# Two of the four latent query sets of the next pair projected at the end of the latent unit, instead of in the forgetting unit after it

## The chip, the cores and the metric

One Trainium2 chip, all 8 cores. Each core runs the same program on its own half of the query blocks of one batch row (4 rows, 2 halves); the cores do not talk to each other. The metric is the device time in microseconds (us) of the slowest core for one execution.

## The reference, cut to what matters

A decoder layer with two attention branches that run side by side on the same normalised input `u`: a latent branch (queries and keys are expanded from small latent rows, plus rotary parts) and a forgetting branch (plain heads, with a learned decay added to the logits). Each has 16 heads of 64 value columns; the outputs are gated, projected, merged and normalised.

```python
u = rmsnorm(h, pre_norm_g[l]);  proj = u @ w_in[l]
(cq, ckv, k_pe_raw, z_mla, fq, fk, fv, f_logit, z_fox, gate_a, gate_b) = jnp.split(proj, ...)
q  = rmsnorm(cq,  mla_q_norm_g[l])  @ w_uq[l]     # per head: 64 plain + 32 rotary columns
kv = rmsnorm(ckv, mla_kv_norm_g[l]) @ w_ukv[l]    # per head: 64 key + 64 value columns
q_m = concat([q_nope, rope(q_pe, pos)]);  k_m = concat([k_nope, rope(k_pe_raw, pos)])
o_mla = causal_block_attention(q_m, k_m, v_mla, MLA_SCALE)
y_mla = (o_mla * silu(z_mla)) @ w_br_mla[l]
o_fox = causal_block_attention(fq, fk, fv, FOX_SCALE, cumsum(log_sigmoid(f_logit + b)))
y_fox = (o_fox * silu(z_fox)) @ w_br_fox[l]
h = h + rmsnorm((sigmoid(gate_a) * y_mla + sigmoid(gate_b) * y_fox) @ w_out[l], post_norm_g[l])
```

## The kernel before

A core holds 33 key blocks of 128 tokens and owns 16 query blocks, which it treats as four query sets M = 0 to 3 of 512 queries. A preamble normalises and transposes the input and makes the latent rows. Then come 16 attention units, two for each pair of heads: the latent unit of pair 0, the forgetting unit of pair 0, the latent unit of pair 1, and so on (`UNITS`). After them the branch projections, the merge and the output follow.

**A unit** sweeps 8 (query set, head) combinations in the order of `SETS`: (2,0), (1,0), (2,1), (1,1), (0,0), (3,0), (0,1), (3,1). Query sets 2 and 1 are therefore done for both heads in the first half of the unit. A sweep has 4M+3 score groups, so a unit has 72. Each group is 1024 columns of score matmuls (line 628) into one of two PSUM tiles `ST`, one exponential of ScalarE over 128x1024 (line 803) into one of four tiles `PTR`, a mask of GpSimd on diagonal groups (line 1216), and 1024 columns of value matmuls (line 645) into an accumulator `OP`, issued three groups later (`LAG`). Two accumulators alternate between sweeps. When a sweep ends, VectorE normalises it (lines 973 to 981: transpose, reciprocal, transpose, product) and frees the accumulator; GpSimd then applies the gate (line 1249).

**Filler.** Between the groups TensorE does the projections that a later sweep needs. There are two PSUM banks `PJ` for them, used in turn; a projection starts only when the copy out of the projection before the last has freed its bank (`freed`, in `tensor_proj`, line 540 on). Latent projections are short for TensorE and not for VectorE:

- latent keys (line 563): 1 matmul of 512 columns, then 2 casts of 64x512 (line 836);
- latent values (line 567): 4 matmuls of 128 columns, then 1 cast;
- latent queries (line 571): two uses of a bank, each 2 matmuls of 512 columns; the first is followed by 2 casts (line 836), the second by 2 products with the rotary table (line 953);
- gates (line 557): 8 matmuls of 512 columns, a tanh on ScalarE (line 745), then 1 product on VectorE (line 927);
- forgetting keys, values and queries (lines 577, 582, 586): 8 times as many matmul columns as the latent keys and values, with the same copies.

The key blocks are in four classes c = 0 to 3 (c = 0 has 9 blocks, the others 8), and class c of queries is query set c. The filler of a latent unit is the forgetting keys and values of classes 0 to 2, then their queries and gates. The filler of a forgetting unit is class 3 of the same pair and then, class by class, all keys, values, queries and gates of the next latent pair.

**What sets the order.** `attention_plan` writes one list before any engine's program is made, and TensorE, ScalarE, VectorE, GpSimd and SyncE each walk it in order. After score group number `done` of a unit, filler is placed until the unit's share `total * done / 69` is reached. Each matmul counts its columns, each copy a fixed number of columns more (`COPY_COLS`: key 3300, value 2000, query 3300 per bank use, gate 1640), and each normalisation 5600 (`NORM_COLS`). Weights are loaded by GpSimd's queue: `pool_weights` for the forgetting projections, `pool_latent_weights` (line 1179 on) and `pool_gate_weights` for the latent ones. The latent weights of pair p+1 are loaded at the end of the forgetting unit of pair p-1.

```python
for M, head in SETS if at else SETS_0:
    ...
        if at < 15:
            budget = -(-total * done // work) - placed
        placed += budget - place(items, budget)
```

Of the kernel before, what the change touches and what calls it, by code (L numbers as in the profile page):

```python
# [123 lines left out]
def of_class(mla, pair, c, kinds):  # L124
    out = []
    for kind in kinds:
        if kind == "k":
            out += [("k", mla, pair, c, t) for t in K_TOK[c]]
        elif kind == "v":
            out += [("v", mla, pair, c, b) for b in V_BLK[c]]  # L130
        else:
            out.append((kind, mla, pair, c, c))
    return out


def attention_plan():

    plan = []
# [69 lines left out]
    def filler(at):  # L208
        mla, pair = UNITS[at]
        items, held = [], []  # L210
        if mla:
            if at == 0:
                items += of_class(True, 0, 3, "kvqz") + [("latent_weights", 1)]
                items += [("cum", k) for k in range(CUM_STEPS)]
            for c in range(3):
                items += of_class(False, pair, c, "kv")
            for c in range(3):
                items += of_class(False, pair, c, "qz")
        else:
            if pair == 7:  # L220
                items.append(("branch_weights", 0))
            items += of_class(False, pair, 3, "kvqz")
            if pair < 7:
                items.append(("weights", pair + 1))
                for c in range(4):
                    items += of_class(True, pair + 1, c, "kvqz")
                if pair < 6:
                    items.append(("latent_weights", pair + 2))
            else:
                items += [("branch_weights", 1), ("branch_weights", 2)]  # L230
                held += [("branch", True, k // 4, k % 4, k) for k in range(EARLY_BRANCH)]
        return items, held

    late = []
    for at, (mla, pair) in enumerate(UNITS):
        plan.append(("unit", (mla, pair)))
        items, held = filler(at)
        total = columns(items) + (NORM_COLS * len(SETS) if at < 15 else 0)
        later = columns(held)
        work = 72 * 23 // 24  # L240
        placed, done = 0, 0
        for M, head in SETS if at else SETS_0:
            slot_o = count["o"] % 2
            count["o"] += 1
            groups = score_groups(M)
            for gi, g in enumerate(groups):
                G = Group(count["n"], mla, pair, head, M, g, gi == 0, gi == len(groups) - 1, slot_o)
                count["n"] += 1
                plan.append(("score", G))
                if len(late) == LAG:  # L250
                    plan.append(("value", late[0]))
                    placed += NORM_COLS if late.pop(0).last and at < 15 else 0
                late.append(G)
                done += 1
                if done == BRANCH_AFTER:
                    items += held
                if at < 15:
                    budget = -(-total * done // work) - placed
                else:
                    budget = total * min(done, BRANCH_AFTER) // BRANCH_AFTER + later * max(done - BRANCH_AFTER, 0) // (work - BRANCH_AFTER) - placed  # L260
                placed += budget - place(items, budget)
        place(items, 1 << 30)
    for G in late:
        plan.append(("value", G))
    return early, plan


def build_program(known):
# [174 lines left out]
    qt, qs, qv, qa, qg = Queue(te), Queue(se), Queue(ve), Queue(ae), Queue(ge)  # L443

    early, plan = attention_plan()

    def urhs(c, M):
# [1024 lines left out]
```

## Time and profile before

| | us |
|---|---|
| median of 3 runs | 2016.32 |
| lowest, highest | 2013.99, 2127.2 |
| the profiled execution's own time | 2013.08 |
| its span, first to last instruction (slowest core) | 2012.0 |
| spans of the 8 cores | 2004.9 to 2012.0 |

The profiled execution lies 3.2 us under the median; 1.1 us of its time lie outside the span. Times within a view count from the start of the span. PE is TensorE's matmuls, PEld its weight loads, DVE is VectorE, ACT is ScalarE and POOL is GpSimd. The exponentials of latent pair 2 begin at 580.1 us and those of the forgetting unit after it at 679.5 us; the next latent unit begins at 773.6 us.

### The profile page before, as it was taken

How to read it: one execution, taken by the hardware profiler on the slowest of the kernel's cores; microseconds unless marked ns; L12 is line 12 of the kernel's file. 1: busy time of each engine (PE TensorE's matmuls, PEld its weight loads, DVE VectorE, ACT ScalarE, POOL GpSimd, SP SyncE). 2: the span in 40 equal slices, each digit the busy share in tenths (PEclk: the TensorE clock that was granted, in tenths of full speed). 3: DMA queues.
4: the chain of work that ended last, by engine and by line, in shares of the span. 5: the costliest groups of instructions: out<-in, count | busy, mean ns of one | idle time of the engine just before them, and what ended most of it. 6: DMA issues, size and time to landing. Idle time of an engine off the chain costs nothing.

```text
span 2012.0 us, 34435 instructions; the slowest of 8 cores (2004.9 to 2012.0 us)
## 1 busy us (share of the span) xinstructions
PE 1862.4 (93%) x11239; PEld 948.9 (47%) x11239; DVE 921.5 (46%) x1523; ACT 1339.6 (67%) x1569; POOL 464.9 (23%) x735
## 2 busy tenths in 40 slices
PE   3666999999999999999999999999999999899998
PEld 2443544454445444544554454445444544444443
DVE  5566435543643364446444633564355433222127
ACT  3784677777777777778777877777778776511123
POOL 4674112111211121111111111221121112112432
PEclk9897999999999999999999999999999999999999
DMA  5642001000110010000001000100010013065318
GB/s 157 166 113 38 25 4 30 17 7 6 27 18 6 6 27 18 6 14 19 17 9 25 9 15 9 25 14 12 6 29 9 7 44 83 3 139 104 54 23 292
DMA packets 47085, 82.07 MB, mean 41 GB/s; under 512 B 10816, under 2 KB 24640, under 8 KB 46720
## 3 DMA queue, kind: packets, MB, share of 16 engines
q1 hardware_dynamic: 32016, 56.43, 9.2%
q0 software_dynamic: 14896, 23.43, 7.8%
q8 instruction: 96, 1.57, 0.3%
q14 instruction: 77, 0.63, 0.1%
HBM read 85.17 MB, written 18.11 MB: 51 GB/s over the span
## 4 chain that ended last, share of the span: by engine, by line
PE 78%; DVE 9%; issue 5%; ACT 4%; POOL 2%; DMA 2%; SPq 0%; DVEq 0%; ACTq 0%; POOLq 0%
PE ST L628 20%; PE OP L645 20%; PE PJ L582 6%; PE PJ L577 5%; PE PJ L557 5%; DVE REGM L836 3%; PE PJ L586 3%; PE ST L692 2%; PE OP L690 2%; PE PJ L692 2%; PE ST L690 2%; ACT PTR L803 2%; PE PJ L498 1%; PE ST L707 1%; DVE SM L973 1%
## 5 line engine op out<-in xcount | busy, mean ns | idle before, releaser
L803 ACT ACTIVATE PTR<-ST 128x1024 bf16<-128x1024 f32 x1152 | 1150.4, 1024 | 391.2 <-PE ST L628 372.8
L836 DVE CAST REGF<-PJ 64x512 bf16<-64x512 f32 (+2 forms) x280 | 183.2, 654 | 454.3 <-PE PJ L582 183.8
L645 PE MATMUL OP<-PTR,REGF 128*128 128x512 bf16 (+3 forms) x1344 | 343.7, 348 | 11.4 <-POOL PTR L1216 8.9
L628 PE MATMUL ST<-REGM 128*128 128x512 bf16 (+3 forms) x1344 | 346.0, 351 | 8.5 <-ACT PTR L803 7.6
L628 PE MATMUL ST<-REGF 68*128 68x512 bf16 (+3 forms) x1344 | 344.2, 348 | 3.7 <-ACT PTR L803 0.7
L645 PE MATMUL OP<-PTR,REGM 128*128 128x512 bf16 (+3 forms) x1344 | 344.9, 350 | 2.3 <-DVE SM L981 2.3
L1216 POOL TENSOR_SCALAR_AFFINE_SELECT PTR<-PTR 128x128 bf16<-128x128 bf16 (+1 forms) x256 | 104.1, 407 | 739.8 <-ACT PTR L803 734.7
L645 PEld LDWEIGHTS OP<-PTR,REGF 128*128 128x128 bf16 x1344 | 124.1, 97 | 140.1 <-issue 18.9
L645 PEld LDWEIGHTS OP<-PTR,REGM 128*128 128x128 bf16 x1344 | 125.2, 98 | 130.3 <-issue 11.6
L628 PEld LDWEIGHTS ST<-REGF 68*128 68x128 bf16 x1344 | 118.2, 97 | 129.2 <-issue 35.9
L628 PEld LDWEIGHTS ST<-REGM 128*128 128x128 bf16 x1344 | 115.3, 98 | 126.7 <-issue 48.2
L836 DVE CAST REGM<-PJ 64x512 bf16<-64x512 f32 (+3 forms) x253 | 162.8, 653 | 22.5 <-PE PJ L571 14.0
L582 PEld LDWEIGHTS PJ<-WT,uT 128*128 128x128 bf16 x2112 | 131.1, 98 | 36.5
L582 PE MATMUL PJ<-WT,uT 128*128 128x128 bf16 x2112 | 145.1, 219 | 0.0
L1249 POOL TENSOR_TENSOR SM<-SM,REGM 64x512 bf16<-64x512 f32 x64 | 73.7, 1151 | 279.3 <-DVE SM L981 279.3
L577 PE MATMUL PJ<-uT,WT 128*128 128x512 bf16 (+1 forms) x576 | 136.7, 361 | 0.5 <-DVE REGF L836 0.5
L557 PE MATMUL PJ<-uT,WT 128*128 128x512 bf16 x488 | 128.7, 379 | 8.8 <-DVE REGM L836 8.8
L1249 POOL TENSOR_TENSOR SM<-SM,REGF 64x512 bf16<-64x512 f32 x64 | 73.6, 1151 | 251.9 <-DVE SM L981 222.5
L973 DVE STREAM_TRANSPOSE SM<-OP 64x512 f32<-64x512 f32 x128 | 91.2, 712 | 70.0 <-PE OP L645 67.9
L977 DVE STREAM_TRANSPOSE SM<-R 64x512 f32<-64x512 f32 x128 | 90.3, 706 | 13.5
L981 DVE TENSOR_TENSOR SM<-OP,SM 64x512 f32<-64x512 f32 x128 | 88.1, 688 | 17.8 <-DVE SM L977 11.1
L498 PE MATMUL PJ<-REGF,uT 128*128 128x176 bf16 (+1 forms) x264 | 50.5, 345 | 44.4 <-ACT uT L723 35.9
(168 smaller groups left out, 1628.9 us busy)
## 6 DMA issues: line engine op xcount, KB each, us to landing
REGF<-xl SPq DMA_DIRECT2D x33, 512.0 KB, 3.9
WT<-w_grp POOLq DMA_DIRECT2D x56, 256.0 KB, 6.5
og_rows<-SM SPq DMA_DIRECT2D x64, 128.0 KB, 1.7
REGM<-xl SPq DMA_DIRECT2D x16, 512.0 KB, 5.7
out<-REGF SPq DMA_DIRECT2D x22, 256.0 KB, 3.7
REGM<-og_rows SPq DMA_DIRECT2D x8, 512.0 KB, 9.3
REGF<-og_rows SPq DMA_DIRECT2D x8, 512.0 KB, 16.0
out<-SM SPq DMA_DIRECT2D x10, 256.0 KB, 3.1
```

What stands on the lines that cost most here:

```text
L557: t = te.matmul(out, lhsT=(WZM if p.mla else WF["z"])[:, c, :], rhs=urhs(c, p.i), start=(c == 0), stop=(c == 7))
L577: t = te.matmul(out[:, 0:tn], lhsT=WF["k"][:, c, :], rhs=uT[:, c, t0:t0 + tn], start=(c == 0), stop=(c == 7))
L582: t = te.matmul(out[:, j * 128:(j + 1) * 128], lhsT=uT[:, cc, blk * 128:(blk + 1) * 128], rhs=WF["v"][:, cc, :], start=(cc == 0), stop=(cc ...
L628: t = te.matmul(ST[s][:, bank, at:at + n], lhsT=key_block(G, blk)[0:rows, :], rhs=query_tile(G)[0:rows, G.M * 512 + off:(G.M + 1) * 512], ...
L645: t = te.matmul(OP[G.slot_o][:, off:512], lhsT=value_block(G, blk), rhs=PT[G.n % 4][:, c0:c0 + n], start=(G.first and j == 0), stop=(G.las ...
L803: ae.activation(out=PT[it.n % 4], in_=ST[it.n % 2][:, :, :].rearrange("p a b -> p (a b)"), func=AF.Exp, scale=float(MLA_SCALE if it.mla el ...
L836: ve.tensor_copy(out=out, in_=in_).then_inc(*dve_done.up(*event))
L973: ve.transpose(out=RT[drow, :], in_=OP[G.slot_o][drow, :]).then_inc(*dve_done.up(("rt0",) + key))
L977: ve.transpose(out=RT[drow, :].rearrange("p (b c) -> p b c", c=32), in_=R16[drow, :].unsqueeze(2).broadcast_to([64, 16, 32])).then_inc(*dv ...
L981: ve.tensor_tensor(out=TMP[orow, :], in0=OP[G.slot_o][orow, :], in1=RT[drow, :], op=ALU.mult).then_inc(*dve_done.up(("norm",) + key))
L1216: ge.affine_select(out=p, in_=p, pattern=[[0, len(at)], [1, 128]], compare_op=ALU.is_ge, fill=0.0, base=0, channel_multiplier=-1).then_inc ...
L1249: ge.tensor_tensor(out=OGS[slot][orow, :], in0=TMP[orow, :], in1=(SZM if it.mla else SZF)[orow, tok], op=ALU.mult).then_inc(*pool_done.up( ...
```

## The change

`filler` gives the latent units of pairs 1 to 6 two more items at the end, the latent query projections of query sets 2 and 1 of the next pair, and takes them out of the forgetting unit that follows. The latent unit of pair 0 and its forgetting unit, and both units of pair 7, keep their items. The second hunk is an assertion over the finished list: it adds no instruction.

```diff
@@ filler
             for c in range(3):
                 items += of_class(False, pair, c, "qz")
+            if 0 < pair < 7:
+                for c in (2, 1):
+                    items += of_class(True, pair + 1, c, "q")
         else:
...
                 items.append(("weights", pair + 1))
                 for c in range(4):
-                    items += of_class(True, pair + 1, c, "kvqz")
+                    items += of_class(True, pair + 1, c, "kvqz" if pair == 0 or c in (0, 3) else "kvz")
@@ attention_plan
+    swept = {}
+    for what, it in plan:
+        if what == "score":
+            swept[it.mla, it.pair, it.M] = swept.get((it.mla, it.pair, it.M), 0) + (it.last and 1)
+        elif what == "part" and it.proj.kind == "q" and it.proj.mla and it.proj.pair:
+            assert swept[True, it.proj.pair - 1, it.proj.c] == 2
```

Because `total` is the sum over a unit's items, the change also moves the places of all other filler in the twelve units it touches.

## Rows read from the trace of the kernel before

**Rows 1.** The page: span, and busy time by engine with share of span.

```profile
span 2012.0 us, 34435 instructions; the slowest of 8 cores (2004.9 to 2012.0 us)
PE 1862.4 (93%) x11239; PEld 948.9 (47%) x11239; DVE 921.5 (46%) x1523; ACT 1339.6 (67%) x1569; POOL 464.9 (23%) x735
```

**Rows 2.** Windows: latent unit 2, forgetting unit 2, latent unit 7.

```profile
core 3: us, PE busy (x) PEld busy (x) DVE busy (x) ACT busy (x) POOL busy (x), PEclk, DMA share, GB/s
580.10:679.50 99.40, 96.84 (x642) 51.49 (x641) 38.14 (x62) 73.40 (x77) 17.16 (x27) 1.00 0.06 12
679.50:773.60 94.10, 89.75 (x524) 44.13 (x522) 55.24 (x88) 73.65 (x77) 18.85 (x30) 1.00 0.09 18
...
1545.60:1643.10 97.50, 96.59 (x642) 51.40 (x640) 38.14 (x62) 73.20 (x76) 15.70 (x24) 1.00 0.03 8
```

**Rows 3.** Waits of PE, pairs 1 to 6 (387 to 1545 us): total, times, longest.

```profile
PE PJ L567 <- DVE REGM L836: 10.5, 18, 0.9
PE OP L645 <- POOL PTR L1216: 8.2, 6, 1.6
PE PJ L557 <- DVE REGM L836: 7.6, 6, 1.3
PE OP L645 <- DVE SM L981: 3.9, 16, 0.4
PE ST L628 <- ACT PTR L803: 3.5, 11, 0.4
PE PJ L571 <- DVE REGM L836: 1.4, 6, 0.2
```

**Rows 4.** Groups by line, forgetting unit 2 (679.5 to 773.6 us).

```profile
line engine op names shapes xcount | busy us, mean ns | idle before us <-releasers
...
L836 DVE CAST REGM<-PJ 64x512 bf16<-64x512 f32 (+3 forms) x35 | 22.5, 652 | 2.8 <-PE PJ L571 1.8 <-PE PJ L567 0.2
...
L953 DVE TENSOR_TENSOR REGM<-PJ,REGM 64x512 bf16<-64x512 f32 x8 | 5.5, 689 | 1.0 <-PE PJ L571 0.8
...
L571 PE MATMUL PJ<-REGM,WT 128*128 128x512 bf16 x16 | 4.9, 378 | 0.2 <-DVE REGM L836 0.2
```

**Rows 5.** Timeline 734.7 to 738.9 us: start, duration, instruction, [idle before <-releaser].

```profile
734.72 0.72 DVE L973 STREAM_TRANSPOSE SM<-OP 64x512 f32<-64x512 f32 x1 [0.20 <-PE OP L645]
...
737.31 1.40 DVE L836 CAST REGM<-PJ 64x512 bf16<-64x512 f32 x2
...
738.86 0.38 PE L557 MATMUL PJ<-uT,WT 128*128 128x512 bf16 x1 [1.26 <-DVE REGM L836]
```

**Rows 6.** Timeline of PE, 711.5 to 714.5 us.

```profile
711.71 0.60 PE L628 MATMUL ST<-REGF 68*128 68x512 bf16 x2
712.15 0.59 PE L645 MATMUL OP<-PTR,REGF 128*128 128x512 bf16 x2
713.63 0.38 PE L567 MATMUL PJ<-WT,REGM 128*128 128x128 bf16 x4 [0.88 <-DVE REGM L836]
```

**Rows 7.** Timeline 754.8 to 759.2 us.

```profile
754.21 0.69 DVE L927 SCALAR_TENSOR_TENSOR REGM<-SM,PJ 128x512 bf16<-128x512 f32 x1 [2.80 <-ACT SM L745]
...
754.82 1.40 DVE L836 CAST REGM<-PJ 64x512 bf16<-64x512 f32 x2
...
756.25 0.72 DVE L973 STREAM_TRANSPOSE SM<-OP 64x512 f32<-64x512 f32 x1
...
758.31 0.68 DVE L981 TENSOR_TENSOR SM<-OP,SM 64x512 f32<-64x512 f32 x1 [0.17 <-DVE SM L977]
...
759.13 0.38 PE L645 MATMUL OP<-PTR,REGF 128*128 128x512 bf16 x1 [0.38 <-DVE SM L981]
```

**Rows 8.** Timeline 658.2 to 663.3 us: five groups without filler.

```profile
659.12 0.59 PE L628 MATMUL ST<-REGM 128*128 128x512 bf16 x2
...
660.16 0.59 PE L628 MATMUL ST<-REGM 128*128 128x512 bf16 x2
...
661.08 0.59 PE L628 MATMUL ST<-REGM 128*128 128x512 bf16 x2
...
662.08 0.59 PE L628 MATMUL ST<-REGM 128*128 128x512 bf16 x2
...
663.27 0.38 PE L628 MATMUL ST<-REGM 128*128 128x512 bf16 x1
```

**Rows 9.** Timeline 579.3 to 584.9 us: start of latent unit 2.

```profile
579.43 0.60 POOL L1183 DMA_DIRECT2D WT<-w_ukv  x1 [0.33 <-issue]
...
584.12 0.54 POOL L1216 TENSOR_SCALAR_AFFINE_SELECT PTR<-PTR 128x384 bf16<-128x384 bf16 x1
...
584.80 0.32 PE L645 MATMUL OP<-PTR,REGF 128*128 128x384 bf16 x1 [1.37 <-POOL PTR L1216]
```

## The prediction

> **What bounds the kernel now.** I read the page first: TensorE is busy for 93% of the span, ScalarE for 67% and VectorE for 46% [rows 1]. Then the windows, unit by unit. A latent unit takes 99.4 us and a forgetting unit 94.1 us, the same in pair after pair, at a granted clock of 1.00 [rows 2]. TensorE's busy time includes the pipelined tail of each matmul, so I count columns instead. Two 512-column score matmuls start 0.44 us before the value matmul behind them (711.71 and 712.15 [rows 6]), so 1024 columns take 0.427 to 0.44 us; I take 2.4 columns per ns, the upper of the clock's two levels, which the granted 1.00 stands for. From the code a unit has 72 groups of 2048 columns = 147,456, or 61.4 us. The filler of a latent unit is 75,776 columns (31.6 us), that of a forgetting unit 57,600 (24.0 us). So the columns need 93.0 us of the latent unit's 99.4 and 85.4 us of the forgetting unit's 94.1. What can be won is the 6.4 and the 8.7 us between.
>
> The waits say who ends them [rows 3]. In pairs 1 to 6 TensorE's largest wait is for casts that must free a projection bank: before latent values 10.5 us in 18, before gates 7.6 us in 6, before latent queries 1.4 us in 6, each of them once or thrice per forgetting unit. VectorE is busy 55.2 us in the forgetting unit and 38.1 us in the latent one [rows 2], so it isn't short of time on the average; it is short in places. The waits for GpSimd's mask (8.2 us in 6) belong to the start of each latent unit, behind the latent weight load [rows 9].
>
> **How a stall shows.** Start-to-start times of the score groups give what each group took beyond its columns. Groups with filler and no wait take 0.02 us more; over 72 groups that is 1.4 us, and it stays. In the forgetting unit the rest is seven bank waits, which measured this way sum to 4.7 us (the largest 1.44, at the gate of class 1 [rows 5]; next 1.05, at 713.63 [rows 6], where it was due at 712.15 + 0.43 = 712.58; then 0.88, 0.41, 0.37, 0.30 and 0.22), and 2.6 us of waits for exponentials or the accumulator. In the latent unit 1.54 us is the mask [rows 9], 0.48 follows it, and about 3 us are short waits in runs of groups without filler. [Rows 8] is such a run, behind a first group that loses nothing: the starts lie 1.04, 0.92, 1.00 and 1.19 us apart against 0.853 us of columns, so it loses 0.19 + 0.07 + 0.15 + 0.34 = 0.75 us.
>
> **The change part by part.** All of it is per pair, and six pairs have it.
>
> *Columns moved.* Two query sets are 2 x 4 matmuls of 512 columns = 4096 columns = 1.71 us out of the forgetting unit and into the latent one; the row has 16 of them, of which 8 move [rows 4]. Since TensorE ends both units this term is -1.71 and +1.71, sum 0. The VectorE work moved is 2 x (2 casts at 0.70 + 2 products at 0.69) = 5.6 us [rows 4, 5]; the latent unit has room for it (38.1 + 5.6 = 43.7 of 99 us).
>
> *Places.* From the costs in the plan, the forgetting unit's total falls from 198,600 to 181,304 columns, so each group gets 2628 instead of 2878; the latent unit's rises from 172,496 to 189,792, 2751 instead of 2500. Dividing the running sum by these rates gives the group after which each item starts; for the kernel before it gives the very places where the trace has them, so I use it for the kernel after. Class 1 of the forgetting unit was keys at 34 and 35, values at 36 and 37, query at 38 to 44, gate at 45. It becomes keys at 37 and 38, values at 44 and 45, gate at 46. Class 2 becomes keys 48, 49, values 51, 52, gate 53; class 3 keys 55, 56, values 62, 63, query 64 to 66, gate 67.
>
> *Bank waits in the forgetting unit.* The gate of class 1 waited because a normalisation from 734.72 us and then the query's casts at 737.31 stood ahead of its bank [rows 5]; with the query gone its bank is freed by the values' cast. By the sum under the next point that cast ends about 0.1 us before or after TensorE asks: 1.44 becomes 0.1. The waits before values come from keys' casts queued behind a normalisation one or two groups earlier [rows 6]. In the new places six groups lie between the keys and values of classes 1 and 3, and two in class 2: 0.88, 0.37, 0.22 and 0.30 go. The third value projection of class 0 keeps some of its 1.05: I count 0.2. The last query's 0.41 becomes 0.1. Together 4.7 becomes 0.4: -4.3 us. The bounds are 0 (all of it returns) and -4.7.
>
> *The accumulator wait.* This is what is late next. A sweep of M = 0 has three groups, so the sweep after it needs the accumulator four groups after the previous sweep's end: at group 43 and at group 61. In the trace the second costs 0.55 us: a gate product and two casts run from 754.21, the normalisation starts only at 756.25 and ends at 758.99, and the value matmul starts at 759.13 [rows 7]. In the new places the gate, then two key projections (36 to 38, and 54 to 56), stand ahead of both. Counting from the end of the gate's matmuls: product by 1.7 us, four casts at 0.70 by 4.5, normalisation at 2.75 by 7.2. TensorE arrives after 1.08 + 1.08 + 0.87 + 1.04 + 0.92 + 1.00 + 0.43 = 6.4. So each waits 0.8 us, against 0.19 and 0.55 now: +0.85. The bounds are 0 and +2.75 for each (the normalisation starts when TensorE already stands).
>
> *Exponentials.* ScalarE needs about 0.97 to 1.02 us per group, a group without filler has 0.87 us of matmuls. The forgetting unit gets more of such groups: runs at 21 to 23, 32 to 34, 39 to 43, 57 to 61 and 70 to 72. With the steps of [rows 8] I get about 2.7 us where 1.9 stands: +0.75 (0 to +2). In the latent unit the denser filler breaks up runs: filler falls on groups 5, 23, 41 and 59, where there was none, which removes 0.48 behind the mask wait and 0.3 in each of two runs; the two query sets lie at 63 to 68 as 1.07 to 1.28 us groups, which ScalarE keeps up with, and the gate's tanh no longer stands just before the bare groups at the end (-0.3, +0.1 for the group at 64). Sum -1.3 (-2 to +1).
>
> *Queues.* SyncE's transfers are unchanged. GpSimd's latent weights come at the same place, behind the mask of group 70, and wait for their own landing, so the 1.54 us stay. The moved projections need weights that landed a whole forgetting unit earlier; no load is added or moved ahead of another. The new query rows overwrite query sets 2 and 1 of the present pair after their last sweep (group 36), in TensorE's own order, so no wait is added.
>
> **The sum.** Forgetting unit: -1.71 - 4.3 + 0.85 + 0.75 = -4.4. Latent unit: +1.71 - 1.3 = +0.4. Per pair -4.0, times six -24 us. The profiled execution's 2013.1 becomes 1989; it lies 3.2 us under the median of the runs shown, so 1992 is the forecast against 2016.3. With the bounds of each term together a pair gains from nothing to 6 us; taking half of each spread, -2 to -5.3 us, gives 1984 to 2004.
>
> **Two rules of the skill, which the sum doesn't use.** The rows give TensorE busy for 89.75 of 94.1 us and 96.84 of 99.4 [rows 2], and by that only 4.35 + 2.56 us per pair would be there to win. The Trainium skill (Perfetto Trace Analysis, Identifying the Most-Contended Engine) says that matmul busy time is no measure of the distance from the peak, because pipelined matmuls look different in a trace from what they cost, and points to the useful work and the weight-load share. By the busy rows the forecast would be capped at 41 us for six pairs; by the column count the cap is 15.1 us per pair. The forecast lies under both.
>
> The granted clock is 1.00 throughout both units, with waits of up to 1.5 us inside [rows 2, 5, 9]. The Trainium skill (TensorE: Matmul & The Clock Gate, A second HAM failure mode: psum-queue depth-cycling) warns that frequent short idling between groups of matmuls that rotate through PSUM banks can make the clock fall again and again. What that would do stands as the fourth rival.
>
> **The rivals.**
>
> 1. *The stalls only change place.* The bank waits come back behind the normalisations of the bare runs, since VectorE's order is fixed and a late cast delays everything after it. For: VectorE has a queue of 7 to 10 us behind each class. Against: 5.6 of its 55 us leave this unit. Then -4.3 is eaten by accumulator and exponential waits, and only part of the latent unit's -1.3 stays: 2008 to 2018, say 2013.
> 2. *The wait for the accumulator takes over: slower.* Place: groups 43 and 61 in both units. Without any change of these waits a pair gains 4.0 + 0.85 = 4.85 us; the break-even is 1.2 us more at each of four places. If the normalisation starts only when TensorE stands (2.75 each, 11 in all, against some 1.4 now), a pair loses 4.7 us: 2044. Against: in the latent unit nothing but one pair of casts comes before them.
> 3. *All stalls of this kind go*, the accumulator waits too, and the bare runs cost what they do now: -1.71 - 4.7 - 0.7 and +1.71 - 2 = -7.4 per pair, 1972.
> 4. *The clock drops in the bare runs.* Matmuls at the lower level take twice as long; two runs of five groups per forgetting unit are 8.5 us of columns, so +8.5 - 4.0 = +4.5 per pair, 2043. Against: equally bare runs stand in the latent units now [rows 8] at 1.00.
>
> **How the numbers follow.** Forecast 0.75, rival 1 0.16, rival 2 0.03, rival 3 0.05, rival 4 0.01. 1992 is the forecast's; the range 1983 to 2007 holds its spread and the near part of rivals 1 and 3. A measurement of this kernel can tell about 2% (40 us) from no change: only rival 3 comes near to faster by that and only rivals 2 and 4 could pass the other side. So faster 0.02, same 0.96, slower 0.02.
>
> **What would show it.** Right: forgetting units of pairs 1 to 6 at 89 to 91 us and latent units at 99 to 100.5; the wait before gates gone and that before latent values under 3 us in all; PE's wait for line 981 up from 3.9 to about 8 us; the mask wait still 8.2. Wrong: latent units above 101, forgetting units above 92, a new wait before line 563 or 571 at the end of the latent unit, or a granted clock under 1.00 there. Wrong in size: waits before gates that stay (my margin there is 0.1 us).

## The result, and the profile after

| | before | changed |
|---|---|---|
| median, us | 2016.32 | 1994.77 (5 executions) |
| lowest | 2013.99 | 1994.46 |
| ratio, 95% interval | | 0.9898, 0.9885 to 0.991 |

In some executions one die ran at a lower clock; they are left out of all ratios here, and where the slowest core of a profile lies on such a die, a core of the other die is read.

The change saves 21.5 us, 1.1%, less than the 2% that the prediction named as the bound of no change, though the interval excludes 1. 1992 was forecast, 1983 to 2007 the range.

The page has the same counts of instructions on all five engines and busy times that differ by 0.5% at most, in a shorter span (against [rows 1]):

```profile
span 1993.4 us, 34429 instructions; the slowest of 8 cores (1985.2 to 1993.4 us)
...
PE 1854.5 (93%) x11239; PEld 949.2 (48%) x11239; DVE 919.7 (46%) x1523; ACT 1338.7 (67%) x1569; POOL 465.6 (23%) x735
```

The windows of latent unit 2, forgetting unit 2 and latent unit 7 (against [rows 2]; total us first, then busy us of each engine, then granted clock):

```profile
core 5: us, PE busy (x) PEld busy (x) DVE busy (x) ACT busy (x) POOL busy (x), PEclk, DMA share, GB/s
577.80:677.50 99.70, 98.07 (x650) 52.36 (x649) 43.46 (x70) 73.03 (x76) 17.11 (x27) 1.00 0.06 12
677.50:767.60 90.10, 87.47 (x516) 43.30 (x515) 49.62 (x80) 73.81 (x78) 18.90 (x30) 1.00 0.09 19
1525.70:1623.20 97.50, 96.59 (x642) 51.43 (x640) 38.13 (x62) 73.19 (x76) 15.70 (x24) 1.00 0.03 8
```

VectorE's busy time went over nearly as counted (5.6 us): 38.14 to 43.46 us in the latent unit, 55.24 to 49.62 in the forgetting unit. The forgetting unit is 4.0 us shorter, the latent unit 0.3 us longer, and unit 7, which the change doesn't touch, is the same to 0.1 us. That is -3.7 us per pair and -22 us for six.

TensorE's waits in pairs 1 to 6 (387 to 1545 us; against [rows 3]: total, times, longest; the changed kernel's lines are 9 further down, so L654 answers to L645, L576 to L567, L990 to L981):

```profile
PE OP L654 <- DVE SM L990: 9.6, 12, 0.9
PE OP L654 <- POOL PTR L1225: 7.8, 6, 1.6
PE ST L637 <- ACT PTR L812: 2.6, 8, 0.3
PE PJ L576 <- DVE REGM L845: 2.3, 6, 0.7
```

The 7.6 us before gates and the 1.4 us before latent queries are gone, the 10.5 us before latent values are 2.3. The wait for the mask stays. The wait for the accumulator has become the largest, 3.9 to 9.6 us. It looks like this in forgetting unit 2 (VectorE first, then TensorE, 726 to 732 us):

```profile
726.11 2.13 DVE L845 CAST REGM<-PJ 64x512 bf16<-64x512 f32 x3
728.28 0.71 DVE L982 STREAM_TRANSPOSE SM<-OP 64x512 f32<-64x512 f32 x1
...
730.31 0.69 DVE L990 TENSOR_TENSOR SM<-OP,SM 64x512 f32<-64x512 f32 x1 [0.17 <-DVE SM L986]
```

```profile
731.15 0.59 PE L654 MATMUL OP<-PTR,REGF 128*128 128x512 bf16 x2 [0.82 <-DVE SM L990]
```

The key casts run without a pause until the normalisation can start at 728.28, and the value matmul of group 43 follows its end at 731.00. It is the same at group 61 (0.78 us of idle time in place of 0.82).

### The profile page after: what moved, and what is told of

Its sections match the earlier page's. It is cut to its first block, busy times and chain, and to the rows that moved or that the text cites. A ratio compares the mean times of both kernels' runs of the same rounds, so it can differ in the third digit from the quotient of the medians.

```text
span 1993.4 us, 34429 instructions; the slowest of 8 cores (1985.2 to 1993.4 us)
## 1 busy us (share of the span) xinstructions
PE 1854.5 (93%) x11239; PEld 949.2 (48%) x11239; DVE 919.7 (46%) x1523; ACT 1338.7 (67%) x1569; POOL 465.6 (23%) x735
## 4 chain that ended last, share of the span: by engine, by line
PE 80%; DVE 7%; issue 4%; ACT 4%; DMA 2%; POOL 2%; SPq 0%; DVEq 0%; ACTq 0%; POOLq 0%
PE ST L637 22%; PE OP L654 21%; PE PJ L591 6%; PE PJ L586 5%; PE PJ L566 5%; PE PJ L595 3%; DVE REGM L845 3%; PE PJ L701 2%; PE OP L699 2%; PE ST L701 2%; PE ST L699 2%; PE PJ L507 1%; PE ST L716 1%; ACT PTR L812 1%; PE PJ L580 1%
## 5 line engine op out<-in xcount | busy, mean ns | idle before, releaser
L654 PE MATMUL OP<-PTR,REGF 128*128 128x512 bf16 (+3 forms) x1344 | 343.2, 348 | 18.4 <-DVE SM L990 9.9
L654 PE MATMUL OP<-PTR,REGM 128*128 128x512 bf16 (+3 forms) x1344 | 344.9, 350 | 0.7 <-DVE SM L990 0.6
L654 PEld LDWEIGHTS OP<-PTR,REGF 128*128 128x128 bf16 x1344 | 123.6, 97 | 147.9 <-issue 27.6
L654 PEld LDWEIGHTS OP<-PTR,REGM 128*128 128x128 bf16 x1344 | 126.0, 98 | 126.4 <-issue 6.0
L990 DVE TENSOR_TENSOR SM<-OP,SM 64x512 f32<-64x512 f32 x128 | 88.1, 688 | 18.5 <-DVE SM L986 11.8
```

The lines of the kernel that those rows point to most:

```text
L654: t = te.matmul(OP[G.slot_o][:, off:512], lhsT=value_block(G, blk), rhs=PT[G.n % 4][:, c0:c0 + n], start=(G.first and j == 0), stop=(G.las ...
L990: ve.tensor_tensor(out=TMP[orow, :], in0=OP[G.slot_o][orow, :], in1=RT[drow, :], op=ALU.mult).then_inc(*dve_done.up(("norm",) + key))
```

## The experiments

Each table row is one run. "Latent" and "forgetting" are the lengths of latent unit 2 and forgetting unit 2, from its windows. Where the text gives the length of the six pairs together, it is the time from the first exponential of latent unit 1 to that of latent unit 7, the median of the 8 cores of the run's profile: 1157.8 us before, 1137.4 in the changed kernel.

| run | ratio to before (95%) | latent | forgetting |
|---|---|---|---|
| before | 1 | 99.4 | 94.1 |
| changed | 0.9898 (0.9885 to 0.991) | 99.7 | 90.1 |
| only query set 1 moved | 0.9904 (0.9882 to 0.9927) | 99.1 | 91.0 |
| only query set 2 moved | 0.9894 (0.9866 to 0.9921) | 99.2 | 90.5 |
| before, query copies cut short | 0.9971 (0.9958 to 0.9983) | 99.9 | 93.1 |
| changed, old pace | 0.9938 (0.9915 to 0.996) | 98.3 | 92.0 |
| changed, values first | 0.9843 (0.9821 to 0.9866) | 99.7 | 88.2 |
| changed, moved copies twice | none | 101.3 | 90.1 |
| changed, weights early | 0.9859 (0.9836 to 0.9882) | 98.3 | 90.1 |
| changed, values first and weights early | 0.9789 (0.9769 to 0.9809) | 98.3 | 88.2 |
| the same with three query sets | 0.984 (0.9818 to 0.9863) | 100.5 | 87.8 |
| before, values first and weights early | 0.993 (0.9906 to 0.9954) | 97.8 | 92.8 |
| before, first bank copied early | 0.9963 (0.9946 to 0.998) | 99.5 | 92.9 |
| three query sets, first bank copied early | 0.9822 (0.9799 to 0.9846) | 99.9 | 87.8 |

### One query set at a time

```diff
-                for c in (2, 1):
+                for c in (1,):
...
-"kvqz" if pair == 0 or c in (0, 3) else "kvz"
+"kvqz" if pair == 0 or c != 1 else "kvz"
```

> Only query set 1 is moved; query set 2 stays in the forgetting unit. Theory (the gain is the end of VectorE's queueing ahead of the gate of class 1 and of the values of classes 1 and 2, plus new places): the 1.44 us wait before the gate of class 1 is gone, waits before values fall to some 1.3 us per forgetting unit, the accumulator wait at group 43 stays near 0.2 and that at group 61 near 0.55; forgetting units 90.5 us, latent units 99.4; about -3.3 us per pair, 1996 to 2000. Rival (each moved query set brings its own half): -1.8 us per pair, 2005.

The other run has 2 in place of 1.

> Only query set 2 is moved; query set 1 stays in the forgetting unit. Theory (what counts is which copies stand ahead of a bank that TensorE wants next): the wait before the gate of class 1 stays at 0.7 us or more, since the query's four copies still follow two normalisations; forgetting units 91.4 to 91.9 us, latent units 98.9; 1999 to 2004, less gain than with query set 1 alone. Rival (one query set is as good as the other, it is the pace): forgetting units 91.0, 1996.

Each set alone brings about the whole gain: the six pairs take 1138.7 us with set 1 moved and 1135.3 with set 2 moved, and the three ratios lie within each other's intervals. So "half each" falls in the first run. In the second run my own theory falls, and its rival comes near (90.5 us against 91.0): the query of class 1 stays and the wait before the gate is gone all the same. Its waits in forgetting unit 2 (678.8 to 769.3 us) are:

```profile
PE PJ L580 <- DVE REGM L845: 1.1, 1, 1.1
PE PJ L576 <- DVE REGM L845: 0.4, 1, 0.4
PE OP L654 <- DVE SM L990: 0.4, 1, 0.4
```

The timeline tells why (PE, then DVE, of the run with only query set 2 moved):

```profile
733.20 0.59 PE L580 MATMUL PJ<-REGM,WT 128*128 128x512 bf16 x2
...
734.50 0.59 PE L580 MATMUL PJ<-REGM,WT 128*128 128x512 bf16 x2
...
736.66 1.02 PE L566 MATMUL PJ<-uT,WT 128*128 128x512 bf16 x4
```

```profile
734.71 1.40 DVE L845 CAST REGM<-PJ 64x512 bf16<-64x512 f32 x2
736.14 1.41 DVE L962 TENSOR_TENSOR REGM<-PJ,REGM 64x512 bf16<-64x512 f32 x2
```

Here the slower pace has put both bank uses of the query later, so that only the second of the two normalisations stands ahead of the casts. They run from 734.71 to 736.1, and the gate asks at 736.66. In the kernel before the query was cut in two by the same two normalisations (PE's timeline, 726 to 741 us):

```profile
730.14 0.59 PE L571 MATMUL PJ<-REGM,WT 128*128 128x512 bf16 x2
...
733.36 0.38 PE L571 MATMUL PJ<-REGM,WT 128*128 128x512 bf16 x1
...
736.35 0.38 PE L571 MATMUL PJ<-REGM,WT 128*128 128x512 bf16 x1
```

Its first bank was full at 730.7, and VectorE cast it from 737.31 on [rows 5]: one list entry covers both banks of a query, and it stands where the second is done. The gate needs that first bank.

The 1.1 us in the run's waits, new in both runs with one set (6.6 us in 6 in each), are of another make. The query of class 3 waits for the bank of a values' projection, and that bank's single cast comes late because a normalisation (755.13 to 757.79) runs ahead of it:

```profile
757.83 1.29 DVE L845 CAST REGM<-PJ 128x512 bf16<-128x512 f32 x2
```

```profile
758.66 0.59 PE L580 MATMUL PJ<-REGM,WT 128*128 128x512 bf16 x2 [1.10 <-DVE REGM L845]
```

### VectorE's work out, or the pace back

The kernel before with the copies of these two query sets cut to 16 of 512 columns:

```diff
+few = 16 if p.mla and p.pair >= 2 and p.c in (1, 2) else 512
-vector_copy(QX[h][0:64, tok], out[64 * h:64 * h + 64, :], ...)
+vector_copy(QX[h][0:64, tok][:, 0:few], out[64 * h:64 * h + 64, 0:few], ...)
```

and the same for the rotary products.

> The kernel before, with the copies of query sets 1 and 2 of the latent pairs 2 to 7 cut from 512 to 16 columns (so most of these queries are left out; TensorE's work and all places stay). Theory: only the waits behind these copies go, that before the gate of class 1 (1.44) and part of those in class 2 (0.5 together); the waits of class 0 (1.05) and before the values of class 1 (0.88, 0.37) stay, since they come earlier. Forgetting units 92.3 us, latent units unchanged: -1.8 us per pair, 2003 to 2007. Rival (the VectorE work taken out is all that counts): forgetting units 90, 1995.

```profile
PE PJ L567 <- DVE REGM L836: 10.6, 18, 0.9
...
PE PJ L557 <- DVE REGM L836: 1.4, 6, 0.2
```

Only the wait before gates shrinks, 7.6 to 1.4 us over six pairs; the one before values stays at 10.6 (10.5 before). The forgetting unit gains 1.0 us, less than the 1.8 expected: the values of class 2 did not profit, and 0.2 us stayed at each gate. The time, a median of 2009.5 us, lies above the 2003 to 2007 expected. Less work on VectorE at the old places therefore brings a quarter of the 4 us, and that at one wait.

The changed kernel at the old pace:

```diff
-        total = columns(items) + (NORM_COLS * len(SETS) if at < 15 else 0)
+        total = columns(items) + (NORM_COLS * len(SETS) if at < 15 else 0) + (17296 if not mla and 0 < pair < 7 else 0)
```

> The changed kernel, but the forgetting units of pairs 1 to 6 keep the pace of before (their total is raised by the 17,296 columns of the moved items), so the same items come as densely as before and end six groups earlier. Theory (the slower pace is half of the gain): waits before values of classes 0 and 1 stay near 2.3 us, the end of the unit gets nine groups without filler; forgetting units 92 us, 2004 to 2008. Rival (taking the queries out is enough, the pace does nothing): 90 us, 1995.

```profile
PE PJ L576 <- DVE REGM L845: 14.8, 24, 0.9
PE OP L654 <- DVE SM L990: 1.5, 6, 0.5
PE OP L654 <- POOL PTR L1225: 1.2, 1, 1.2
```

The waits before values come back, 14.8 us in 24, and the forgetting unit stands at 92.0, as expected. That is 1.9 us over the changed kernel for the same matmuls and copies: the places are half of the forgetting unit's gain. This edit did a second thing that I hadn't written down: the filler ends at group 63, so the latent weights load there, and the mask wait at the start of the latent unit is gone (98.3 us; one wait of 1.2 is left of six). So the six pairs together take only 4.7 us more than in the changed kernel, 1142.1. The executions took 1997.7 to 2003.1 us, under the 2004 to 2008 expected.

### The accumulator wait

```diff
-"kvqz" if pair == 0 or c in (0, 3) else "kvz"
+"kvqz" if pair == 0 or c == 0 else "vkqz" if c == 3 else "vkz"
```

> The changed kernel with values ahead of keys in classes 1 to 3 of the next pair's latent projections (one cast per bank instead of two stands ahead of the normalisation). Theory (the two accumulator waits of 0.99 and 0.95 us are the price of four key casts queued ahead): PE's wait for the normalisation at groups 43 and 61 falls to the 0.3 us of a bare run; forgetting units 88.7 us, 1986 to 1989. Rival (VectorE is in arrears anyway, the wait moves to a gate or query bank): no change, 1995.

```profile
PE OP L654 <- POOL PTR L1225: 7.1, 6, 1.4
PE ST L637 <- ACT PTR L812: 2.6, 8, 0.3
PE PJ L576 <- DVE REGM L845: 2.3, 6, 0.7
```

The wait for line 990 isn't in the list any more and nothing stands in its place. 1.9 us per pair come back, somewhat more than the 1.4 expected, and the time is 1983.5 us instead of 1986 to 1989. By the starts of the score groups, groups 43 and 61 now lose 0.19 us each where they lost 0.99 and 0.95. So most of the accumulator wait was the price of the key casts ahead of the normalisation.

### Does the latent unit have room

Every copy of the moved queries done twice:

```diff
+if p.mla and p.pair >= 2 and p.c in (1, 2):
+    vector_copy(QX[h][0:64, tok], out[64 * h:64 * h + 64, :], ("twice", u, h))
+    qv.wait_ge(dve_done, ("twice", u, h))
 vector_copy(QX[h][0:64, tok], out[64 * h:64 * h + 64, :], ...)
```

and the same for the rotary products.

> The changed kernel with every copy of the moved queries done twice, one after the other, at the end of the latent unit (5.6 us more of VectorE's time per pair there). Theory (the latent unit has room on VectorE, so the moved copies cost nothing): latent units 99.5 to 100.0 us, in all 0 to +3 us against the changed kernel, 1995 to 1998. Rival (VectorE's time is paid there too): at least half of 5.6 us per pair, 2012 or more.

Neither. The profiled execution took 2004.5 us, another 2003.1, and the latent unit 101.3, 1.6 us more for 4.9 us more of busy VectorE (48.37 against 43.46); the other 0.7 us of the second copies fall behind the end of the unit. Its waits in latent unit 2 (581.9 to 683.2 us):

```profile
PE OP L654 <- POOL PTR L1231: 1.4, 1, 1.4
PE PJ L580 <- DVE REGM L968: 0.7, 1, 0.7
PE PJ L580 <- DVE REGM L845: 0.6, 1, 0.6
```

The first line is the old mask wait; the other two are new, both in front of query set 1's banks. So the moved copies once are hidden, and the cover is used up when they are twice as long. VectorE is idle for some 50 us of this unit, and TensorE waits for it all the same: the second copies stand between two uses of one bank, and the idle time lies elsewhere.

### The mask wait

```diff
             for c in range(3):
                 items += of_class(False, pair, c, "kv")
+                if c == 0 and 0 < pair < 7:
+                    items.insert(4, ("latent_weights", pair + 1))
...
-                if pair < 6:
-                    items.append(("latent_weights", pair + 2))
```

> The changed kernel, but the next pair's latent weights and gate weights are loaded after group 12 of the latent unit instead of at the end of the forgetting unit before it. Theory (the 1.56 us mask wait at the start of each latent unit is the price of a weight load ahead of the mask in GpSimd's queue, and no diagonal group follows group 12 for four groups): the wait for the mask is gone, latent units 97.9 to 98.2 us, -9 us, 1984 to 1988. Rival (the load then holds up the masks at groups 16 and 18, or the wait is for something else): no change, 1995.

```profile
578.30:676.60 98.30, 98.03 (x650) 52.40 (x649) 43.47 (x70) 73.07 (x76) 17.78 (x28) 1.00 0.06 12
676.60:766.70 90.10, 87.47 (x516) 43.30 (x515) 49.65 (x80) 73.79 (x77) 17.89 (x28) 1.00 0.09 19
```

(Columns as in the windows above.) The latent unit is 1.4 us shorter, at 98.3 just over the 97.9 to 98.2 expected, and the forgetting unit is the same; by its ratio the time is 0.9859 x 2016.3 = 1988. The wait for the mask is absent from the list. With it goes a spread: in the changed kernel's profile the latent units of pairs 1 to 6 take 99.3 to 100.1 us, by core and pair, and here 98.3 or 98.4 on all 8 cores.

### Both, and a third query set

> The changed kernel with both: values ahead of keys in classes 1 to 3, and the weights loaded after group 12 of the latent unit. Theory (two independent waits): the gains add, forgetting units 88.2 us, latent units 98.0, 1972 to 1977. Rival (they share a queue, the second brings less): 1980 or more.

```profile
575.60:673.90 98.30, 98.03 (x650) 52.38 (x648) 43.46 (x70) 73.01 (x76) 17.77 (x28) 1.00 0.06 12
673.90:762.10 88.20, 87.17 (x516) 43.30 (x515) 49.89 (x80) 73.58 (x78) 17.87 (x28) 1.00 0.10 19
```

The gains add to the tenth of a microsecond per unit: the six pairs take 1118.9 us, 18.5 less than in the changed kernel, where the two orders alone bring 11.0 and 7.6. This version is the best of the study: 1972.4 to 1977.3 us, by the ratios 2.1% (1.9 to 2.3) under the kernel before and 1.1% under the changed one.

The third set, `for c in (2, 1, 0)` in the latent unit and `"kvz"` for class 0:

> As the run with both, and query set 0 of the next pair is moved to the end of the latent unit as well (its last sweep ends at group 57). Theory (what stays of the bank waits is small, so the third set brings little): forgetting units 86.8 to 87.4 us, latent units 98.7 to 99.2, 1970 to 1976. Rival (the latent unit's end gets too thin or too long): slower than the run with both by 3 us or more.

The rival holds: 0.5% slower than two sets by the ratios (0.984 against 0.9789), 8.0 us over the six pairs. The forgetting units are as expected but for unit 2 (87.8; the others take 87.0 to 87.3 us). The latent unit takes 100.5 us instead of 98.3, of which 0.85 are the moved columns. VectorE and TensorE at its end:

```profile
662.99 0.69 DVE L990 TENSOR_TENSOR SM<-OP,SM 64x512 f32<-64x512 f32 x1
663.72 1.41 DVE L845 CAST REGM<-PJ 64x512 bf16<-64x512 f32 x2
```

```profile
659.45 0.59 PE L580 MATMUL PJ<-REGM,WT 128*128 128x512 bf16 x2
...
665.27 0.38 PE L580 MATMUL PJ<-REGM,WT 128*128 128x512 bf16 x1 [1.16 <-DVE REGM L845]
```

It is the split query again. The first bank was full at about 660, was copied from 663.72, behind the normalisation of group 60, and the next query waited until 665.27.

### Is the move needed at all

The two orders put into the kernel before, with no query moved.

> The kernel before (no query moved) with values ahead of keys in classes 1 to 3 and the weights loaded in the latent unit. Theory (the change's own gain is separate from these two): latent units 97.4 to 97.7 us, as that of pair 7; forgetting units 92.5 to 93.3, since the gate's wait of 1.44 stays; 2000 to 2004. Rival (the new order of copies alone relieves VectorE, the move isn't needed): forgetting units 91 or less, 1990 or less.

```profile
PE PJ L557 <- DVE REGM L836: 7.6, 6, 1.3
PE PJ L567 <- DVE REGM L836: 5.3, 6, 0.9
PE PJ L563 <- DVE REGM L836: 5.0, 6, 0.8
```

97.8 and 92.8 us, as the theory has it to 0.1 us. The gates' wait is untouched; a wait before keys is new. The move brings another 1.4% on top of both (0.9789 against 0.993).

### The first bank copied early

The last two runs test what the second had shown. VectorE's casts of a query's first bank are taken out of the query's entry and get one of their own, where the bank's two matmuls end:

```diff
-if copied(p, u)[0] is dve_done:
+if copied(p, u)[0] is dve_done and not (p.mla and p.pair >= 2):
...
+elif what == "part" and it.proj.kind == "q" and it.proj.mla and it.proj.pair >= 2 and it.end == 2:
+    qv.wait_ge(proj_done, u)
+    for h in range(2):
+        vector_copy(QXM[h][0:64, p.i * 512:(p.i + 1) * 512], PJX[b][64 * h:64 * h + 64, :], ...)
 elif what == "proj":
```

> The kernel before (no query moved); VectorE copies a latent query's first bank as soon as its two matmuls are done, and no longer after the second bank's. Theory (the gate of class 1 waited because its bank, filled at group 38, was copied only after the query's second part at group 44 and the two normalisations in between): the 1.44 us wait is gone, the accumulator waits stay as they are, forgetting units 92.6 to 92.9 us, latent units unchanged; -1.3 us per pair, 2006 to 2010. Rival (VectorE is short of time there, an earlier copy only pushes the normalisation of group 39 back): the wait turns up at the accumulator, forgetting units 93.8 or more, 2014.

Its waits in pairs 1 to 6 (core 7):

```profile
PE PJ L567 <- DVE REGM L836: 10.5, 18, 0.9
PE OP L645 <- POOL PTR L1222: 8.4, 6, 1.7
PE OP L645 <- DVE SM L981: 3.9, 16, 0.4
```

The 7.6 us before gates are gone, the accumulator's 3.9 haven't moved, and VectorE's work is what it was (55.24 us busy in the forgetting unit in both). This wait was made by the order of VectorE's list alone. It is worth 1.2 us of the change's 4.0 in the forgetting unit; the waits before values (10.5 us) are untouched.

> The kernel with three query sets moved, values first and weights early, and in it the same early copy of the first bank. Theory (its loss against two sets was the 1.16 us wait at the end of the latent unit for a first bank that was copied only after the normalisation of group 60): latent units 99.1 to 99.5 us, forgetting units 87.0, 1972 to 1977, level with the version of two sets. Rival (three query sets are too much for VectorE in ten groups): latent units stay at 100.5, 1982 or more.

```profile
...
PE PJ L580 <- DVE REGM L962: 2.5, 6, 0.5
PE OP L654 <- DVE SM L990: 1.6, 7, 0.5
```

Half of the theory holds. The latent unit falls by 0.6 us to 99.9, not to 99.5; the wait for a first bank is replaced by one for a second bank (line 962, 2.5 us in 6). 1978.75 us is better than three sets without it, but not level with two sets and above the 1972 to 1977 expected; the six pairs take 1123.2 us against 1118.9. The starts of the score groups account for the 1.6 us that this latent unit is longer than with two sets: 0.85 are columns, 0.59 are lost at the second bank and 0.16 in the group after it, and some 0.1 is one more wait for an exponential.

## Why the prediction was right, and where it wasn't

The time (1994.8 against 1992) and the sign of every term were as forecast. Term by term, from the starts of the score groups in unit 2:

- *Columns moved, VectorE's work moved.* As counted; both windows show it.
- *Places.* The items lie where the division put them.
- *Bank waits*, forecast 4.7 to 0.4. They are 0.6: 0.50 and 0.10 in class 0 (0.2 was forecast), nothing at the gate and at the last query. That is -4.1 instead of -4.3.
- *Accumulator*, forecast +0.85. This term was undersized: groups 43 and 61 lose 0.99 and 0.95 instead of 0.8 each, +1.2 in all. The normalisation ended where I had put it, 7.3 us after the gate's matmuls (723.74 to 731.00), and TensorE was there at 6.4; I had left out the step from the end of the product to the start of the matmul, 0.15 us (731.00 to 731.15).
- *Exponentials.* Forecast +0.75 us, to 2.7, in the forgetting unit; measured about +0.55, to 2.4 (what is left of 90.1 us after 83.7 of columns, the 1.4 that stays and the two terms above). The latent unit came out at +0.3 instead of +0.4; which groups lose less there is seen in their starts alone, no run takes this term by itself.
- *Sum of the forgetting unit.* -1.71 - 4.07 + 1.2 + 0.55 = -4.0, against -4.4. The accumulator and the bank waits are 0.35 and 0.23 us dearer than forecast, the exponentials 0.2 cheaper; over six pairs that is most of the 2.8 us by which the time was missed. No large errors cancel.
- *Queues.* The mask wait stayed, 8.2 and 7.8 us.

What failed is a cause. The prediction says of the gate of class 1 that "with the query gone its bank is freed by the values' cast", as though the query had to go. The run with only query set 2 moved keeps it and has no wait, and the early copy removes the wait with all places kept. The cause of this wait is a list entry that copies two banks only when the second is full, with two normalisations in between. From the trace of before this could have been read: the bank's matmuls end at 730.7, its casts start at 737.31. It explains the 1.44 us of the gate. The other waits that went, those before values, are the queueing behind normalisations that the prediction described, and the places removed it: at the old pace the values' groups lose 3.6 us in unit 2 and the gate nothing.

A second thing was missing, a statement on what each half is worth. I had added terms as if each set had its share. The runs with one set show that either set alone brings about all of it; the second takes 0.9 us out of the forgetting unit in one case and 0.4 in the other, and puts the accumulator waits and its columns back.

Rival 1 (the stalls only change place) was partly right: of 4.1 us of bank waits saved, 1.2 came back at the accumulator. Rival 2's place was the right one, but at 0.99 and 0.95 us instead of 2.75 each, and only in the forgetting unit. With these waits there, rival 3 (all of them go) is out. Rival 4 isn't seen: the granted clock is 1.00 in every unit read.

## What to carry to other kernels

When TensorE's filler shares two PSUM banks and another engine empties them in a fixed order, look for the entry that empties a bank long after it is full; giving the first bank an entry of its own brought 0.4% here, more than a third of what moving the work brought, and left every matmul in its place. Average idle time of the copying engine says little: what counts is what stands between two uses of one bank, and whether a long step (here a normalisation of 2.75 us) falls in it. After a change of pace look at the next resource that is freed by the same queue, here the accumulator, and let the shorter copies go first.

## What the runs showed that I had not expected

The forgetting units repeat to a tenth of a microsecond: those of the same plan take 88.2 us in both kernels with values first and 90.1 in three kernels without, on different cores. Latent units do so only where the mask doesn't wait for the weight load: with the load early all are 98.3 or 98.4, in the changed kernel they take 99.3 to 100.1, and with values first up to 102.7. The 7 us between the cores of one execution lie mostly outside the six pairs (1157.6 to 1158.4 us before), in the preamble, the first and last units and what follows them. Differences of 1 us per unit can therefore be read from one profile where no such load stands in the way; the total needs several executions.
